# A decoder layer with RWKV-7 mixing: where DVE normalises the previous half

**Profile.** How to read it: one execution, slowest core, us unless ns; L and a number is a source line. 1 busy time by engine, 2 the same in 40 slices (tenths; PEclk the granted TensorE clock), 3 DMA queues, 4 the chain that set the end, 5 groups by cost and what they waited for, 6 DMA issues and landing times. The chain is left out here.

```text
span 2003.1 us, 38817 instructions
## 1 busy us (share of the span) xinstructions
PE 1837.5 (92%) x12344; PEld 915.0 (46%) x12345; DVE 789.1 (39%) x1391; ACT 850.5 (42%) x1125; POOL 379.3 (19%) x561
## 2 busy tenths in 40 slices
PE   4999898999988988989998899999999999999991
PEld 4434343356567657667744543333333333333330
DVE  5852515645545554621277222222222222222224
ACT  4352535324333333412250255555555555555553
POOL 1030302111101111100021312222222222222220
PEclk7999998989999999999999999999999999999995
DMA  9900100300100100060040578999999999999957
GB/s 386 345 4 0 31 0 0 66 0 2 35 2 3 35 1 3 2 248 0 8 181 21 220 255 267 331 337 336 332 334 342 359 363 340 335 327 331 328 144 272
DMA packets 112547, 346.96 MB, mean 173 GB/s; under 512 B 15041, under 2 KB 36929, under 8 KB 109889
## 3 DMA queue, kind: packets, MB, share of 16 engines
q1 hardware_dynamic: 91072, 282.13, 37.9%
q0 software_dynamic: 19584, 60.31, 12.7%
q10 hardware_dynamic: 1792, 3.17, 0.4%
HBM read 298.92 MB, written 57.67 MB: 178 GB/s over the span
## 5 line engine op out<-in xcount | busy, mean ns | idle before, releaser
L2114 PE MATMUL bank<-mixed,ex_xT 128*64 128x512 f32 x1056 | 467.3, 595 | 1.4 <-ACT ex_xT L2171 1.4
L2116 PE MATMUL bank<-ex_wgu,ex_xT 128*64 x1056 | 467.3, 595 | 0.0
L2149 ACT ACTIVATE mixed<-ex_wgu 128x2048 f32 x134 | 255.2, 1905 | 58.0 <-DVEq L2218 58.0
L2114 PEld LDWEIGHTS bank<-mixed,ex_xT 128*64 128x64 f32 x1056 | 139.2, 137 | 269.3 <-issue 261.4
L2129 PE MATMUL bank<-mixed,ex_hidT 128*64 128x512 f32 x536 | 246.0, 602 | 2.7 <-ACT mixed L2154 2.7
L2132 PE MATMUL bank<-ex_wd,ex_hidT 128*64 x536 | 246.0, 602 | 0.0
L2231 DVE TENSOR_TENSOR ex_sig<-ex_sig,bank 128x256 f32<-128x256 f32 x66 | 27.8, 421 | 476.3 <-ACT ex_sig L2181 476.3
L2064 POOL DMA_INDIRECT ffn_rows<-mixed,ex_tok_out x67 | 107.1, 1598 | 564.3 <-DVE mixed L2246 537.1
L2181 ACT ACTIVATE ex_sig<-bank 128x256 f32<-128x256 f32 x66 | 25.3, 384 | 309.5 <-PE bank L2116 309.5
L2246 DVE SCALAR_TENSOR_TENSOR mixed<-bank,ex_wt,hT 128x512 f32<-128x512 f32 x134 | 100.6, 750 | 136.2 <-PE bank L2132 133.2
L2116 PEld LDWEIGHTS bank<-ex_wgu,ex_xT 128*64 128x64 f32 x1056 | 139.2, 137 | 2.4 <-issue 2.3
(11 more groups left out here) (512 smaller groups left out, 3058.7 us busy)
## 6 DMA issues: line engine op xcount, KB each, us to landing
ex_wgu<-in_w_exp_gu SPq DMA_DIRECT2D x64, 2048.0 KB, 9.7
ex_wd<-in_w_exp_down_rows SPq DMA_DIRECT2D x64, 1024.0 KB, 9.9
ada_late<-in_w_ada SPq DMA_DIRECT2D x8, 2048.0 KB, 7.5
wada<-in_w_ada SPq DMA_DIRECT2D x8, 1024.0 KB, 10.4
ex_wgu<-ffn_rows SPq DMA_DIRECT2D x16, 512.0 KB, 9.3
h_rows<-ex_wgu SPq DMA_DIRECT2D x9, 512.0 KB, 3.1
hT<-in_x SPq DMA_DIRECT2D x8, 512.0 KB, 7.6
x_transposed<-mixed SPq DMA_DIRECT2D x1, 4096.0 KB, 16.1
```

The costliest lines, as they stand in the source:

```text
L2114: nc.tensor.matmul(bank[2 + q % 2][HB:P, :], xbT[q % 2][:, k, HB:P], b_gu[:, k * GU:(k + 1) * GU], start=(k == 0), stop=(k == DK - 1))
L2116: last = nc.tensor.matmul(bank[2 + q % 2][0:HB, :], xbT[q % 2][:, k, 0:HB], wgu[:, bass.ds(slot, 1), k, :].rearrange("p b n -> p (b n)"), ...
L2149: nc.scalar.activation(b_gu[:, h * KH * GU:(h + 1) * KH * GU], wgu[:, bass.ds(slot, 1), h * KH:(h + 1) * KH, :].rearrange("p b k n -> p (b ...
```

**Starting point.**

| what | value |
|---|---|
| median of 3 runs | 2005.59 us |
| profiled execution, own time | 2005.09 us |
| profiled execution, span | 2003.1 us |
| PE busy | 1837.5 us (92%) |
| DVE busy | 789.1 us (39%) |
| ACT busy | 850.5 us (42%) |
| POOL busy | 379.3 us (19%) |
| mean granted TensorE clock | 0.959 of full |
| first and last start of L911 (reciprocal of the normalisation) | 485.0 and 877.3 us |

**Computes.**

```python
def step(state, inp):
    r_t, w_t, k_t, v_t, a_t, b_t = inp
    sa = jnp.einsum('bhvk,bhk->bhv', state, a_t)
    state = (state * w_t[:, :, None, :] + sa[..., None] * b_t[:, :, None, :]
             + v_t[..., None] * k_t[:, :, None, :])
    return state, jnp.einsum('bhvk,bhk->bhv', state, r_t)
...
y = rwkv7_scan(rh, wh, kh, vh, -kk, kk * ah)
mean = jnp.mean(y, axis=-1, keepdims=True)
var = jnp.mean(jnp.square(y - mean), axis=-1, keepdims=True)
y = ((y - mean) * lax.rsqrt(var + RW_GN_EPS)).reshape(B, S, C) * ln_g + ln_b
bonus = (jnp.sum(rh * kh * r_k, axis=-1, keepdims=True) * vh).reshape(B, S, C)
return (y + bonus) * g, v
```

**Change tried.** In the program of DVE, the wait for the standard deviation and the three operations of `normalise` move from ahead of H to behind the second addition of Hs. The operations and all other queues stay as they are.

```diff
                     v(tt(value[hf][:], bank[7][:], e["v"], ALU.mult), f"bon{hf}")
 
-                    dve.wait_ge(Sr.sem, Sr.at(f"std{hf}"))
-                    ln = [pc["ln_g"], pc["ln_b"]] if hf else [last_ln[:, 0:1], last_ln[:, 1:2]]
-                    normalise(v, *ln, f"ln{hf}")
                     for q in range(2):
                         dve.wait_ge(Sr.sem, Sr.at(f"G{hf}{q}"))
                         v(tt(GB["H"][q][:], GB["G"][q][:], mask("ident"), ALU.add), f"H{hf}{q}")
                     for q in range(2):
                         v(tt(GB["H"][q][:], src("Hs", q), GB["H"][q][:], ALU.add), f"Hs{hf}{q}")
+                    dve.wait_ge(Sr.sem, Sr.at(f"std{hf}"))
+                    ln = [pc["ln_g"], pc["ln_b"]] if hf else [last_ln[:, 0:1], last_ln[:, 1:2]]
+                    normalise(v, *ln, f"ln{hf}")
                     for c in range(CH):
                         dve.wait_ge(Tr.sem, Tr.at(f"U{hf}{c}"))
```

**Predicted.** The prediction took a serial chain across TensorE, ScalarE and DVE as the bound, with the normalisation ending the wait for H. Six halves at 3.0 us give 18 us, less 1 to 2 us for the clock: 1989 us, range 1984 to 1996 us.

**Effect.** Change in run time: -1.0%.

The changed kernel took 1985.08 us (median of 4 runs, 1983.38 to 1986.86) against 2004.48 us before (median of 4, 2002.95 to 2010.59). The ratio is 0.9895 with a 95% interval of 0.9876 to 0.9914. In a second series the same kernel took 1988.13 us against 2005.97 us, ratio 0.9916 (0.9899 to 0.9932). By these ratios the gain is some 21 us in the first series and 17 us in the second (the medians lie 19.4 and 17.8 us apart); 16.6 us were forecast.

What follows compares the result with a forecast made beforehand.

Steps and rivals of the forecast that it cites:

- The normalisation ended the wait for H: RWKV stage: Hs on TensorE waits for H, which DVE forms only after three normalising operations, 4.7 us; moved, H runs at about 558.
- collision of H with GpSimd: The H pair took 1.83 us, against 0.42 us for one such operation, during GpSimd's first addition; the change would end this.
- by a small margin: Ahead of U: the moved normalisation ends at about 567.5, X, W1 and Z at 567.0 or earlier, so the normalisation ends the wait.
- GpSimd in the way of U and S: GpSimd's two 1.4 us operations might hold first U and S steps, returning 11 us; with half clock, 2005 us.
- The clock: the step that failed: Ahead of the U chain TensorE idles over a microsecond and may get a lower clock: 1 to 2 us taken off the gain.
- 3.0 us a half: In the half shown, U starts at 567.6 instead of 570.54, taken as the gain of each half.
- the forecast's 18 us: The gain of six halves of the RWKV stage at 3.0 us each, before the deduction for TensorE's clock.
- 562.8 and 567.6 us: Trace times forecast for the half shown: DVE free after the Hs sums at about 562.8, U starting at 567.6.

**Why the prediction was nearly right, and where it failed.**

The forecast was 1989 us; the changed kernel took 1985.08 us, and 1988.13 us in a second series. The direction, the wait and its new releaser were right. Two sizes were not: 1 to 2 us were taken off for a lower TensorE clock ahead of U that did not come, and the gain of a half was worked out from one half that was not like the others.

**The normalisation ended the wait for H: right.** The forecast said that the inverse products waited for H, which DVE formed only behind a normalisation of 4.7 us that the chain does not need. Moved behind the last addition of Hs, it overlaps with X, W1 and Z on TensorE and ScalarE. This is the main cause. Measured from the start of the bonus product to the first copy of U, at full TensorE clock, a half took 12.53 us before and 10.02 us after. Six times 2.51 us is 15.1 us of the 19.45 us by which these stretches differ between the two profiles.

**How the 2.51 us divide: runs.** With GpSimd's additions put later and nothing else, the Hs additions ended 7.59 us after the start of the bonus product in halves whose Hs was at full clock, in place of 8.52: 0.93 us for the collision of H with GpSimd. With H ahead of the normalisation and Hs behind it, they ended at 7.27 us: 0.32 us more. From there X, W1 and Z need 4.0 us, so U started at 11.28 us; with Hs ahead of the normalisation as well it starts at 10.02: the last 1.25 us. There the Hs additions end at 5.29 us and U could start at 9.29, which it did when the reciprocal was left out; the normalisation now holds it for 0.73 us. The forecast had this too: U set by the end of the normalisation, "by a small margin".

**GpSimd in the way of U and S: it was not.** The strongest way to no gain was that GpSimd's two operations would hold the first U and S steps as they had held H, and that 11 us would come back. After the change they ran beside them (1.27 us each), and the U copy kept its 225 ns (224 before), the S step its 281 ns. H reads both its inputs from SBUF; the U copy reads PSUM, the S step and the Hs addition read one of each, and the Hs addition had kept its 0.42 us beside GpSimd before the change too, which could have been read there. By the Trainium skill, "SBUF — State Buffer", section "SBUF: two separate sides", a DVE operation with two SBUF inputs and a GpSimd operation that reads SBUF exclude each other for a whole instruction, whichever starts first. The traces agree: with DVE's order as before, one of the H pair took 1.37 us in place of 0.42.

**The clock: the step that failed.** The forecast took "off 1 to 2 us", because TensorE would idle ahead of the U chain and might get a lower clock there. After the change TensorE waits 0.5 us for Z and 0.8 to 0.9 us for U, and the clock stayed at 2.4 GHz from the bonus product into the U chain in all six halves of one profile and in five of six in the other; the sixth lost 0.5 us in its U chain. So the deduction was 1 to 2 us where 0 and 0.5 us were measured. The clock mattered at the old place instead. In the kernel before, five of six halves had a stretch at half clock (1.2 GHz) behind the wait of 1.9 to 2.4 us for H, and took 0.51 to 1.15 us longer than the sixth: 4.5 us in all, of which 4.4 are the clock's (the first half takes 0.1 us more at full clock too, 10.11 us after the change). The forecast had seen the half clock there but gave it no term of its own. That it is TensorE's idling that counts was tested: with added products that kept it busy during the wait, and DVE's order unchanged, all six halves had the full clock up to U, and so had all six with GpSimd's additions moved as well. By the Trainium skill, "TensorE: Matmul & The Clock Gate", section "Part 1: The HAM clock gate", TensorE's clock is set to one of two levels by how busy it has been recently; these rows agree, with a granted clock of 1.00 beside the added products and 0.50 behind the waits. Not all of the 4.4 us are kept: behind the U chain of the first half the clock fell in the kernel after and not in the one before, and the part up to the next bonus product was 1.2 us longer.

**3.0 us a half: the other mis-sized term.** It was worked out from a half that took 13.40 us before, 0.87 us of which was clock. Six times that is 5.2 us of clock inside the forecast's 18 us, against 4.4 measured. The same half had its F late: TensorE's issue had paused ahead of T, and F was in SBUF 4.39 us after the start of the bonus product in place of 3.93. Before the change that was hidden behind the wait for H, but the forecast built its new chain on it: DVE free at 5.7 us and U at 10.4 to 10.5 us, where 5.30 and 10.03 were measured. So the order and the collision got some 13 us where they were worth 15.1. That the forecast's times on the trace, 562.8 and 567.6 us, stand beside 562.85 and 567.58 in the profile after is chance: the bonus product of this half starts 0.41 us later there. The errors partly cancel: 13 and 5 less 1 to 2 make 16.6, where 15.1 and 4.4 make 19.5 in these stretches. That the total came so near is in part luck.

**What stays open.** With GpSimd's additions moved alone the kernel gained 10.3 us in its median but only 3.1 us in the stretches of its profile. How many of its other runs escaped the half clock is not known. Nor is it for the kernel before, of which there is one profile, so the 4.4 us of clock are those of one execution. And the total of the changed kernel differed by some 3 us between two series (1985.08 and 1988.13 us), inside what the intervals allow.

**What to carry to other kernels.**

In the queue of an engine, work that nobody waits for soon belongs behind the last short operation that a chain across engines waits for, and in front of a wait that is about as long as the work; its gain ends where it becomes the new releaser (here after 2.51 us of a possible 3.24 a half). Before taking a size from one repetition, compare all of them. Here six halves that should be alike differed by up to 1.15 us, which was TensorE's clock behind an idle stretch and so a term of its own, and the one that the forecast was built on had a late F besides. Times of two profiles are compared from a common start (here the bonus product), not as they stand. A neighbour slowed by another engine (0.42 us that becomes 1.37) is also worth a look, and whether it will happen in the new place was told here by where the operands lie.

**What the runs showed of the hardware that was not expected.**

The half clock behind a wait is not a fixed price. In the kernel with GpSimd's additions later it struck all six halves behind waits of 2.4 us and cost 7.1 us, in the kernel before five of six behind 1.9 to 2.4 us (4.5 us), in the kernel with H ahead of the normalisation and Hs behind it four of six behind 2.1 us, and in the changed kernel one of twelve behind 0.9 us, and then only in the U chain. A half that escapes it can pay later: in the kernel before, the one half without it had the clock fall behind its U chain, where 16 projection products took 8.83 us and not 7.13.

TensorE's issue paused ahead of T in the second half of the first pair, in five of the eight profiles, and in no other half: by 0.24 or 0.25 us in three (the kernel before among them; T and F came 0.46 us late), by 0.79 us in the kernel whose TensorE was kept busy (1.0 us late), by 0.52 us in the second profile of the changed kernel (0.73 us late), and not at all in its first. Before the change such a pause was hidden behind the wait for H; in the changed kernel it is on the path. Its cause is open.
